# Two edits to the mixer of a two-layer hybrid decoder: scale and offset of the spatial gate's norm moved behind its matrix product, and six buffers in place of two for the convolution's results

## The chip, the cores and the metric

One Trainium2 chip, all 8 of its cores. Each core computes one of the 8 batch elements with the same program, and no core reads another's data. The metric is the device time of the slowest core in microseconds (us); lower is better.

## What is computed

Two layers on x of 2048 positions by 1024 channels. In each, RMSNorm(x) @ W_in gives the inputs of four groups of 256 channels, then W_out, a gated feed-forward net with a causal convolution of width 3 and a gated embedding follow. Two of the four groups matter here:

```python
def spatial_gating(z, ln_g, ln_b, ws, bs):          # group B
    u, v = jnp.split(jax.nn.gelu(z), 2, axis=-1)
    v = layer_norm(v, ln_g, ln_b)                   # (v - mean) * rstd * g + b over 256 channels
    v = v.reshape(B, S // c, c, nh, -1)             # chunks of c = 128 positions, nh = 4 heads
    w = ws * jnp.tril(jnp.ones((c, c), ws.dtype))
    s = jnp.einsum("hij,bnjhd->bnihd", w, v) + bs.T[None, None, :, :, None]
    return u * s.reshape(B, S, -1)

def conformer_conv(z, dw_w, dw_b, ...):             # group C
    a, g = jnp.split(z, 2, axis=-1)
    y = causal_dwconv(a * jax.nn.sigmoid(g), dw_w, dw_b)    # 31 taps, depthwise
    y = jax.nn.silu(layer_norm(y, ln_g, ln_b))
    return y @ pw_w + pw_b
```

Group A is block-sparse attention, group D differential attention.

## The kernel before

Activations are kept feature-major: channels on partitions, positions along the free axis, in NT = 4 tiles of 512 positions. The order of the work is written out by hand: `mixer_order()` (from line 468) makes one list of tokens per layer, BODY, and each engine walks it in order (`pe_token`, `act_token`, `dve_token`, `pool_token`) and does its part of each token. SyncE issues its DMAs in an order of its own (`sp_mixer`, line 2039 on). Every engine is in order, so a wait holds back all that stands behind it in its list.

A layer's mixer has two parts. The first part (`first`) runs the projections of attention group A (`proj`, `rot`, `vp`), the gate's v and u (`gv`, `u`) and the convolution's inputs (`cga`). The second part runs the attention in four phases, ("a",0), ("d",0), ("a",1), ("d",1), one step per 128 keys. Between the steps stand filler tokens: the projections of the next phase, the convolution (`dc`, `cy`, `diag`) in phase ("d",0), the convolution's norm in phase ("d",1). Two rings hand out PSUM banks: `ring_early` deals banks 0 to 5 in turn in the first part and goes on where it stopped in the next layer; `ring_fill` deals banks 6 and 7 to the fillers. The scores of attention use the pairs (0,1) and (2,3). A bank is taken again only when its last reader has ended.

**The gate's norm.** ScalarE writes gelu(v) as `vgl`, 16 chunks of 128x256. VectorE takes mean and variance (`gv`, lines 1619 and 1621), ScalarE makes rstd (`rsd`), VectorE makes -mean*rstd (`nmr`, line 1627). Token `gl` n then normalizes chunk n in three steps on three engines through four f32 buffers VT: ScalarE scales and shifts by rstd and nmr (line 1300), VectorE multiplies by the gain (line 1633), GpSimd adds the offset and writes `vgl` back (line 1914). Tokens gl 0 to 7 stand in tile 3 ahead of `("u", 3, 1)`, gl 8 to 15 among the `cga` tokens. Ahead of gl 0 stands `wsb`: VectorE masks the four gate matrices (line 1693). Token `mm` t, cc multiplies the chunks of a tile with the masked matrices (line 1004), VectorE adds the bias `gb` (line 1701) into `mixed`, and GpSimd multiplies by u (line 1910). The last of `mm` in the first part is (2,1); the first scores follow.

**The convolution.** The 256 channels are 8 groups g of 32. Token `dc` g (three parts of three matrix products, line 1016) fills a bank of `ring_fill`, token `cy` g copies it with the bias to one of two bf16 buffers in `stmp` (line 1711), and SyncE stores it with four DMAs (line 2092) to `catT` in its final order. The buffer is g % 2:

```python
if g >= 2:
    e.wait_ge(*st_cy[g % 2].at(l, g - 2))
```

so `cy` g waits on VectorE until the store of group g - 2 has landed. `diag` g + 3 (line 1644) follows. The first readers of the stored result are the tokens `lq` (GpSimd, line 1927) and `l0` (TensorE, line 1029) in phase ("d",1); they wait in `cy_landed` for the stores.

**Other traffic.** Token `pc` on GpSimd (every sixth attention step) issues a DMA that casts a block of a feed-forward weight from f32 to bf16 in HBM (lines 1879 to 1885); GpSimd waits for nothing to issue it. SyncE also loads the tables of the rotary embedding (line 2037) at the phase changes.

Of the kernel before, what the change touches and what calls it, by code (L numbers as in the profile page):

```python
# [91 lines left out]
def _host_params(inp):  # L92
    vd = np.stack([np.stack([_fm(inp[k][l], 8) for k in ("pre_mix_norm", "post_mix_norm", "pre_ffn_norm", "post_ffn_norm", "pe_gate_norm")], 1) for l in range(L)], 1)
    vg = np.stack([np.stack([_fm(inp[k][l], 2) for k in ("conv_dw_b", "conv_ln_g", "conv_ln_b", "conv_pw_b", "out_norm_a", "out_norm_b", "out_norm_c")], 1) for l in range(L)], 1)
# [16 lines left out]
    glnb = np.stack([np.stack([np.broadcast_to(np.asarray(inp[k][l], np.float32)[None, :], (128, 256)) for k in ("gmlp_ln_g", "gmlp_ln_b")], 1) for l in range(L)], 0)  # L111
# [7 lines left out]
    return np.ascontiguousarray(pv.astype(np.float32)), np.ascontiguousarray(glnb), gb, wsT, np.ascontiguousarray(wph.reshape(128, L * 288))  # L119
# [54 lines left out]
def build(known=None):  # L174
# [13 lines left out]
    glnb_d = din("glnb", [L, 128, 2, 256])  # L188
# [18 lines left out]
    with es:  # L207
# [25 lines left out]
        vg = PVv("vg", L * 7 * 2).rearrange("p (l v c) -> p l v c", l=L, v=7)  # L233
# [28 lines left out]
        glnb = tile_(ph, "glnb_sb", 512).rearrange("p (v d) -> p v d", v=2)  # L262
# [108 lines left out]
        st_cy = [sig("st_cy%d" % i) for i in range(2)]  # L371
# [17 lines left out]
        vnm = sig("act_vnorm")  # L389
# [5 lines left out]
        ofin, lamd, qms, wsm, bnst, vln, smx, vone, lnb = [sig(n) for n in ("dve_ofin", "dve_lam", "dve_qm", "dve_ws", "dve_bn", "dve_vln", "dve_smix", "dve_vone", "dve_lnbias")]  # L395
# [4 lines left out]
        vadd = sig("pool_vadd")  # L400
# [4 lines left out]
        VT = [vtmp] + [sq[i].bitcast(F32) for i in range(3)]  # L405
        cyo = [stmp.bitcast(BF16)[:, 0:512], stmp.bitcast(BF16)[:, 512:1024]]
# [56 lines left out]
        def mixer_order():  # L463
# [5 lines left out]
            for t in range(NT):  # L469
# [577 lines left out]
        def pe_token(e, l, tok, ring, tail=False):  # L1047
# [198 lines left out]
        def act_token(e, l, tok):  # L1246
# [48 lines left out]
            if kind == "gl":  # L1295
                n = a[0]
                e.wait_ge(*lnb.at(l, n // 8))
                if n >= 4:
                    e.wait_ge(*vadd.at(l, n - 4))
                e.activation(out=VT[n % 4], in_=vgl[:, n, :], func=AF.Identity, scale=rsd[:, n:n + 1], bias=nmr[:, n:n + 1]).then_inc(*vnm.tick(l, n))  # L1300
# [328 lines left out]
        def dve_vln(e, l, n):  # L1629
            if n == 0:  # L1630
                e.wait_ge(*ld_g.at(l))
# [14 lines left out]
        def dve_token(e, l, tok):  # L1646
# [39 lines left out]
            if kind == "wsb":  # L1686
# [5 lines left out]
                for h in range(4):  # L1692
                    e.tensor_tensor(out=wsb[:, h, :], in0=wsf[:, h, :], in1=TRIL, op=ALU.mult).then_inc(*wsm.tick(l, h))
            if kind == "mm":
# [6 lines left out]
                e.tensor_tensor(out=mixed(t, cc), in0=PS.of("mm", l, t, cc), in1=gb[:, cc, :], op=ALU.add).then_inc(*smx.tick(l, t, cc))  # L1701
            if kind == "diag":
                dve_diag(e, l, *a)
            if kind == "cy":
                g = a[0]
                e.wait_ge(*dconv.at(l, g))
                if g >= 2:
                    e.wait_ge(*st_cy[g % 2].at(l, g - 2))
                else:
                    e.wait_ge(*mixm.at(l, NT - 1, 1))  # L1710
                e.tensor_scalar(out=cyo[g % 2], in0=PS.of("dc", l, g), scalar1=dwb[:, l, g:g + 1], scalar2=None, op0=ALU.add).then_inc(*cyc.tick(l, g))
# [175 lines left out]
        def pool_token(e, l, tok):  # L1887
# [151 lines left out]
        def sp_mixer(e, l):  # L2039
# [6 lines left out]
            e.dma_start(out=glnb, in_=glnb_d[l]).then_inc(*ld_g.tick16(l, 0))  # L2046
# [133 lines left out]
def _prep_inputs(inp):  # L2180
    cmat, cf, ind = _host_consts()
    pv, glnb, gb, wsT, wph = _host_params(inp)
# [3 lines left out]
    shared = dict(cmat=cmat, cf=cf, ind=ind, pv=pv, glnb=glnb, gb=gb, wsT=wsT, wph=wph)  # L2186
# [26 lines left out]
```

## Time and profile before

| what | us |
|---|---|
| runs of the kernel | 2523.7, 2332.83, 2487.56 (median 2487.56) |
| profiled execution, its own time | 2329.49 |
| its span, first to last instruction, slowest core | 2327.9 |
| spans of the eight cores | 2311.0 to 2327.9 (cores 1 and 7: 2327.9) |
| TensorE / VectorE / ScalarE / GpSimd busy in the span | 2020.9 / 1356.8 / 1314.5 / 956.5 |

The span is from the first to the last instruction of a core; the execution's own time is 1.6 us longer. An engine is busy while an instruction of it runs; TensorE is also counted busy when its clock is at half rate. The profile is of one execution, and rows are of core 1 where no other core is named.

### The profile page before, as it was taken

To read this page: it belongs to the slowest core of one execution; us is meant where nothing else is said; L and a number is where in the kernel's file an instruction comes from. 1 tells how busy PE (TensorE), PEld (TensorE's weight loads), DVE (VectorE), ACT (ScalarE), POOL (GpSimd) and SP (SyncE) were. 2 spreads that over 40 slices of the span, in tenths; PEclk is the share of its full clock that TensorE was granted. 3 is DMA by queue.
4 is the path that set the end of the run, shared out by engine and by line. 5 is a ranking of instruction groups with operands and counts; after the bars stand their busy time and mean duration, and the time that the engine had idled before them with its cause. 6 is when DMAs were issued, how large, how long until landed. Compare 5 with 4: busy or idle time off the path is not lost.

```text
span 2327.9 us, 44587 instructions; the slowest of 8 cores (2311.0 to 2327.9 us)
## 1 busy us (share of the span) xinstructions
PE 2020.9 (87%) x13408; PEld 1009.2 (43%) x13408; DVE 1356.8 (58%) x2141; ACT 1314.5 (56%) x2126; POOL 956.5 (41%) x978
## 2 busy tenths in 40 slices
PE   5987858679999999999889877786899999999998
PEld 2544535344344444444345544453444443444443
DVE  5673523753776837566676644246357677374746
ACT  5745546686664627364454646567757464373623
POOL 4452303433672616262616433134276363161613
PEclk9999979989999999999999989898999999999999
DMA  8435553622354454443553446265214644544426
GB/s 202 118 62 83 89 69 68 122 73 82 98 176 142 136 172 141 141 147 108 153 149 69 76 82 95 44 91 106 101 53 137 183 135 149 164 139 142 145 85 195
DMA packets 87266, 274.69 MB, mean 118 GB/s; under 512 B 26784, under 2 KB 28704, under 8 KB 83392
## 3 DMA queue, kind: packets, MB, share of 16 engines
q1 hardware_dynamic: 73888, 214.45, 28.8%
q0 software_dynamic: 13152, 57.38, 16.6%
q8 instruction: 123, 2.02, 0.4%
q14 instruction: 103, 0.84, 0.1%
HBM read 306.09 MB, written 57.67 MB: 156 GB/s over the span
## 4 chain that ended last, share of the span: by engine, by line
PE 50%; issue 12%; DVE 11%; POOL 9%; ACT 8%; DMA 8%; SPq 1%; DVEq 0%; ACTq 0%; POOLq 0%
PE psp L1144 12%; PE psp L1154 11%; PE psp L940 5%; PE psp L1133 4%; POOL yt L1947 4%; PE psp L877 3%; ACT P L1236 3%; PE psp L961 3%; POOL fT L1960 3%; DMA catT<-stmp 3%; PE psp L862 2%; DVE tap L1774 2%; PE psp L1165 2%; PE psp L899 2%; DMA wdns<-wdn_s 2%
## 5 line engine op out<-in xcount | busy, mean ns | idle before, releaser
L1144 PE MATMUL psp<-hT_sb,wups 128*128 128x512 bf16 x2816 | 627.6, 379 | 21.6 <-DVE tap L1776 15.3
L1236 ACT ACTIVATE P<-psp 128x1024 bf16<-128x1024 f32 x480 | 414.8, 893 | 193.7 <-PE psp L940 91.4
L1144 PEld LDWEIGHTS psp<-hT_sb,wups 128*128 128x128 bf16 x2816 | 270.3, 98 | 363.4 <-issue 48.4
L1154 PE MATMUL psp<-fT,wdns 128*128 128x512 bf16 x1408 | 314.3, 379 | 7.0 <-DMA wdns<-wdn_s 3.5
L1774 DVE SCALAR_TENSOR_TENSOR tap<-psp,pv_sb,tap 128x511 f32<-128x511 f32 x352 | 262.5, 746 | 79.5 <-ACT tap L1446 67.5
L1446 ACT ACTIVATE tap<-psp,pv_sb 128x512 f32<-128x512 f32 x352 | 269.0, 775 | 36.3 <-PE psp L1144 33.5
L1776 DVE SCALAR_TENSOR_TENSOR tap<-psp,pv_sb,tap 128x510 f32<-128x510 f32 x352 | 263.5, 749 | 38.1 <-DVE tap L1774 1.8
L940 PE MATMUL psp<-Qm,Kd 128*128 128x512 bf16 (+3 forms) x640 | 192.9, 374 | 78.8 <-ACT P L1236 75.7
L1960 POOL TENSOR_TENSOR fT<-tap 128x512 bf16<-128x512 f32 x176 | 225.9, 1285 | 54.8 <-ACT tap L1451 54.2
L1371 ACT ACTIVATE sq<-psp 128x512 bf16<-128x512 f32 x128 | 76.1, 596 | 288.8 <-PE psp L1154 250.9
L1766 DVE TENSOR_SCALAR yt<-psp,pv_sb 128x512 f32<-128x512 f32 x96 | 72.0, 750 | 278.5 <-ACT sq L1371 278.5
L1947 POOL TENSOR_TENSOR yt<-yt,rsY 128x512 f32<-128x512 f32 x128 | 170.5, 1337 | 125.5 <-ACT rsY L1376 125.5
L1154 PEld LDWEIGHTS psp<-fT,wdns 128*128 128x128 bf16 x1408 | 136.8, 98 | 176.6 <-issue 15.8
L1980 POOL TENSOR_TENSOR tap<-tap,corr 128x4 f32<-128x4 f32 x132 | 35.2, 266 | 426.1 <-DVE tap L1776 426.1
L961 PE MATMUL psp<-vD,P 128*128 128x65 bf16 x2176 | 126.0, 201 | 28.0 <-DVE ods L1596 25.3
L877 PE MATMUL psp<-hT_sb,ws 128*128 128x512 bf16 x512 | 133.4, 392 | 18.1 <-ACT zb L1216 5.2
L961 PEld LDWEIGHTS psp<-vD,P 128*128 128x128 bf16 x2176 | 109.6, 103 | 89.5 <-issue 55.3
L1952 POOL TENSOR_TENSOR x<-x,yt 128x512 f32<-128x512 f32 x104 | 139.0, 1336 | 17.6 <-POOL yt L1947 8.5
L1451 ACT ACTIVATE tap<-tap 128x512 f32<-128x512 f32 x176 | 110.4, 628 | 52.8 <-POOL tap L1980 52.5
L1165 PE MATMUL psp<-hT_sb,wgs 128*128 128x512 bf16 x512 | 122.6, 381 | 17.4 <-DMA wgs<-wgt_s 7.5
L1760 DVE SCALAR_TENSOR_TENSOR hT_sb<-x,pv_sb,rsX 128x512 bf16<-128x512 f32 x160 | 132.7, 864 | 2.7 <-ACT rsX L1376 2.7
L1133 PE MATMUL psp<-catT,ws 128*128 128x512 bf16 x512 | 115.4, 379 | 1.1 <-issue 1.1
(191 smaller groups left out, 2835.2 us busy)
## 6 DMA issues: line engine op xcount, KB each, us to landing
wups<-wup_s SPq DMA_DIRECT2D x176, 512.0 KB, 3.3
wdns<-wdn_s SPq DMA_DIRECT2D x64, 704.0 KB, 4.5
wup_s<-w_up POOLq DMA_DIRECT2D x44, 512.0 KB, 9.7
wgs<-wgt_s SPq DMA_DIRECT2D x32, 512.0 KB, 5.1
wdn_s<-w_down POOLq DMA_DIRECT2D x16, 704.0 KB, 12.4
ws<-w_in POOLq DMA_DIRECT2D x40, 256.0 KB, 6.1
xst<-xT SPq DMA_DIRECT2D x16, 512.0 KB, 14.8
x<-xT SPq DMA_DIRECT2D x4, 2048.0 KB, 8.7
```

Of the source, the lines that this page charges most:

```text
L877: i = e.matmul(PS.of("proj", *key), lhsT=W(g, c, kind)[:, kc, :], rhs=hT[:, kc, sl(t)], start=kc == 0, stop=kc == 7)
L940: i = e.matmul(pair[:, m, c0:512], lhsT=keys[:, kt * 128:(kt + 1) * 128], rhs=q[:, c0:512], start=True, stop=jd < 0)
L961: i = e.matmul(tok_all(PS.of("O", l, *unit, m), h, j), lhsT=p_slot(st)[:, m, j * 128:(j + 1) * 128], rhs=v_and_one(g, kt, h), start=kt == ...
L1133: i = e.matmul(pair[:, dd, :], lhsT=W("o", 2 * db + dd)[:, kc, :], rhs=catT[:, kc, sl(t)], start=kc == 0, stop=kc == 7)
L1144: i = e.matmul(pair[:, gi, :], lhsT=wups[n % 3][:, kc, gi, :], rhs=hT[:, kc, sl(t)], start=kc == 0, stop=kc == 7)
L1154: i = e.matmul(bank, lhsT=wdns[n % 2][:, j, :], rhs=fT[:, j, :], start=j == 0, stop=j == NJ - 1)
L1236: e.activation(out=p_slot(st)[:, :, c0:512], in_=PS.of("s", l, *st)[:, :, c0:512], func=AF.Exp, scale=0.125 if st[0] == "a" else DSCALE).t ...
L1446: e.activation(out=tap[TAP_AT[key]][:, gi, :], in_=ps, func=AF.Identity, scale=fcw[:, l, jj, 2:3], bias=fcb[:, l, jj:jj + 1]).then_inc(*ut ...
L1774: e.scalar_tensor_tensor(out=tp[:, gi, 1:512], in0=ps[:, 0:511], scalar=fcw[:, l, jj, 1:2], in1=tp[:, gi, 1:512], op0=ALU.mult, op1=ALU.ad ...
L1776: e.scalar_tensor_tensor(out=tp[:, gi, 2:512], in0=ps[:, 0:510], scalar=fcw[:, l, jj, 0:1], in1=tp[:, gi, 2:512], op0=ALU.mult, op1=ALU.ad ...
L1947: e.tensor_tensor(out=yc, in0=yc, in1=rsY, op=ALU.mult).then_inc(*ymul.tick(l, grp, t, c))
L1960: e.tensor_tensor(out=fT[:, j, :], in0=tp[:, 0, :], in1=tp[:, 1, :], op=ALU.mult).then_inc(*fmul.tick(l, t, j))
```

## The change

`gl` n becomes one VectorE instruction in place, vgl = vgl * rstd + nmr; its steps on ScalarE and GpSimd go, and so do VT and the load of gain and offset (`glnb`; an unnamed tile keeps the memory layout). Gain and offset, one value per channel, act behind the product: s = g * (W v') + b * rowsum(W) + bs. A new token `wr` behind `("u", 3, 1)` takes one bank of `ring_early`, computes the row sums by a product of a matrix of ones with the masked matrices, and adds b times them into `gb` with four VectorE instructions. `mm` then scales its result by g and adds `gb` in one instruction. The convolution's results get six buffers: two in `stmp`, two in `lnd`, two in `ocp`.

```diff
-        VT = [vtmp] + [sq[i].bitcast(F32) for i in range(3)]
-        cyo = [stmp.bitcast(BF16)[:, 0:512], stmp.bitcast(BF16)[:, 512:1024]]
+        cyo = [b.bitcast(BF16) for b in (stmp[:, 0:256], stmp[:, 256:512], lnd[:, 0, 0:256], lnd[:, 0, 256:512], ocp[:, 0, 256:512], ocp[:, 1, 256:512])]
...
                 first += [("u", t, 1)]
+                if t == 3:
+                    first += [("wr",)]
...
         def pe_mix(e, l, ring, t, cc):
-                e.wait_ge(*vadd.at(l, n))
+                e.wait_ge(*vnm.at(l, n))
...
         def cy_landed(e, l):
-            e.wait_ge(*st_cy[0].at(l, 6))
-            e.wait_ge(*st_cy[1].at(l, 7))
+            for g in range(2, 8):
+                e.wait_ge(*st_cy[g % 6].at(l, g))
...
+            if kind == "wr":
+                bank = pe_take(e, ("wr", l), ring.take(), (gbd, l, 3))
+                e.wait_ge(*wsm.at(l, 3))
+                e.matmul(bank, lhsT=ONES, rhs=wsb.rearrange("p h i -> p (h i)"), start=True, stop=True).then_inc(*wrow.tick(l))
...
-            if kind == "gl":
-                ...
-                e.activation(out=VT[n % 4], in_=vgl[:, n, :], func=AF.Identity, scale=rsd[:, n:n + 1], bias=nmr[:, n:n + 1]).then_inc(*vnm.tick(l, n))
...
         def dve_vln(e, l, n):
-            e.wait_ge(*vnm.at(l, n))
-            e.tensor_tensor(out=VT[n % 4], in0=VT[n % 4], in1=glnb[:, 0, :], op=ALU.mult).then_inc(*vln.tick(l, n))
+            e.wait_ge(*lnb.at(l, n // 8))
+            e.tensor_scalar(out=vgl[:, n, :], in0=vgl[:, n, :], scalar1=rsd[:, n:n + 1], scalar2=nmr[:, n:n + 1], op0=ALU.mult, op1=ALU.add).then_inc(*vnm.tick(l, n))
+
+        def dve_gate_bias(e, l):
+            e.wait_ge(*wrow.at(l))
+            rows = PS.of("wr", l)
+            for h in range(4):
+                r, cc = own_rows(h % 2), h // 2
+                e.scalar_tensor_tensor(out=gb[r, cc, :]..., in0=rows[r, h * 128:(h + 1) * 128].unsqueeze(1).broadcast_to([64, 4, 128]), scalar=vg[r, l, 8, cc:cc + 1], in1=gb[r, cc, :]..., op0=ALU.mult, op1=ALU.add).then_inc(*gbd.tick(l, h))
...
-                e.tensor_tensor(out=mixed(t, cc), in0=PS.of("mm", l, t, cc), in1=gb[:, cc, :], op=ALU.add).then_inc(*smx.tick(l, t, cc))
+                e.wait_ge(*gbd.at(l, 3))
+                e.scalar_tensor_tensor(out=mixed(t, cc), in0=PS.of("mm", l, t, cc), scalar=vg[:, l, 7, cc:cc + 1], in1=gb[:, cc, :], op0=ALU.mult, op1=ALU.add).then_inc(*smx.tick(l, t, cc))
...
-                if g >= 2:
-                    e.wait_ge(*st_cy[g % 2].at(l, g - 2))
+                if g >= 6:
+                    e.wait_ge(*st_cy[g % 6].at(l, g - 6))
...
-                e.tensor_scalar(out=cyo[g % 2], in0=PS.of("dc", l, g), ...)
+                e.tensor_scalar(out=cyo[g % 6], in0=PS.of("dc", l, g), ...)
...
-            if kind == "gl":
-                n = a[0]
-                e.wait_ge(*vln.at(l, n))
-                e.tensor_tensor(out=vgl[:, n, :], in0=VT[n % 4], in1=glnb[:, 1, :], op=ALU.add).then_inc(*vadd.tick(l, n))
...
-            e.dma_start(out=glnb, in_=glnb_d[l]).then_inc(*ld_g.tick16(l, 0))
```

## Rows read from the trace of the kernel before

**Rows 1.** The page's costliest group: busy us, mean ns | idle before, releaser.

```profile
L1144 PE MATMUL psp<-hT_sb,wups 128*128 128x512 bf16 x2816 | 627.6, 379 | 21.6 <-DVE tap L1776 15.3
```

**Rows 2.** Chain that ended last, layer 0's store: start, duration (us), what.

```profile
293.11 30.38 DMA catT<-stmp
...
324.80 2.72 PE psp L1016 x6
```

**Rows 3.** Timeline of TensorE around that store: start, duration, what [idle before <-releaser].

```profile
324.80 2.72 PE L1016 MATMUL psp<-yph,diag 128*128 128x512 bf16 x6 [21.51 <-DVE stmp L1711]
```

**Rows 4.** Timeline of layer 1 at the same place, all engines.

```profile
1465.45 0.75 DVE L1711 TENSOR_SCALAR stmp<-psp,pv_sb 128x512 bf16<-128x512 f32 x1 [18.68 <-DMA catT<-stmp]
1466.67 2.72 PE L1016 MATMUL psp<-yph,diag 128*128 128x512 bf16 x6 [19.17 <-DVE stmp L1711]
```

**Rows 5.** Waits over the span, us, times: core 7's two, then the copy's on core 3.

```profile
PE psp L1016 <- DVE stmp L1711: 40.3, 2, 20.2
DVE stmp L1711 <- DMA catT<-stmp: 39.3, 2, 19.7
...
  DMA catT<-stmp: 45.1, 2
```

**Rows 6.** Windows: busy PE, PEld, DVE, ACT, POOL, then granted clock, DMA share, GB/s.

```profile
303.50:324.80 21.30, 0.00 (x1) 0.03 (x2) 1.22 (x2) 0.72 (x1) 0.00 (x0) 0.62 0.84 108
324.80:329.40 4.60, 4.60 (x25) 2.04 (x26) 0.80 (x1) 0.88 (x1) 0.00 (x0) 0.55 0.12 29
1466.60:1471.00 4.40, 4.33 (x18) 1.89 (x19) 0.87 (x1) 0.61 (x1) 0.00 (x0) 0.50 0.13 30
```

**Rows 7.** Timelines: GpSimd's casts ahead of the stall; the first reader of the stores.

```profile
290.96 2.46 POOL L1881 DMA_DIRECT2D wup_s<-w_up  x5
...
424.65 0.38 PE L1029 MATMUL psp<-catT,cmat_sb 128*128 128x512 bf16 x1
```

**Rows 8.** DMA queues from 280 to 330 us: packets, MB, share of 16 engines.

```profile
q0 software_dynamic: 400, 4.46, 73.7%
```

**Rows 9.** Lines and timeline: prices of the gate's instructions and their nearest kin.

```profile
L1570 DVE TENSOR_SCALAR Qm<-Qd,cf_sb x64: 338/346/1390, 188.9 to 1597.7; 128x512 bf16<-128x512 bf16 x64
L1774 DVE SCALAR_TENSOR_TENSOR tap<-psp,pv_sb,tap 128x511 f32<-128x511 f32 x352 | 262.5, 746 | 79.5 <-ACT tap L1446 67.5
188.94 1.64 DVE L1570 TENSOR_SCALAR Qm<-Qd,cf_sb 128x512 bf16<-128x512 bf16 x2
189.16 1.27 POOL L1860 TENSOR_TENSOR Qd<-t 128x512 bf16<-128x512 f32 x1 [4.27 <-DVE t L1510]
```

**Rows 10.** Timeline of layer 0, first part: the masked matrices and TensorE's idles.

```profile
100.18 0.90 DVE L1693 TENSOR_TENSOR wsb<-wsf,cf_sb 128x128 bf16<-128x128 f32 x4
106.46 1.89 PE L862 MATMUL psp<-hT_sb,ws 128*128 128x512 bf16 x8 [1.50 <-ACT catT L1281]
110.20 0.62 PE L1004 MATMUL psp<-wsb,vgl 128*64 128x128 bf16 x8 [1.86 <-ACT sg L1288]
111.35 3.61 PE L862 MATMUL psp<-hT_sb,ws 128*128 128x512 bf16 x16 [0.52 <-DVE catT L1685]
```

**Rows 11.** Timeline of layer 1, the same place.

```profile
1245.47 13.98 PE L862 MATMUL psp<-hT_sb,ws 128*128 128x512 bf16 x64
1247.83 1.83 DVE L1693 TENSOR_TENSOR wsb<-wsf,cf_sb 128x128 bf16<-128x128 f32 x4
1260.65 3.61 PE L862 MATMUL psp<-hT_sb,ws 128*128 128x512 bf16 x16 [0.60 <-DVE catT L1685]
```

**Rows 12.** First scores: TensorE's wait in layer 0, its start in layer 1, VectorE there.

```profile
133.35 0.38 PE L940 MATMUL psp<-Qa,Kaug 128*128 128x512 bf16 x1 [2.43 <-DVE lnd L1701]
1280.44 0.38 PE L940 MATMUL psp<-Qa,Kaug 128*128 128x512 bf16 x1 [0.22 <-issue]
1281.48 0.68 DVE L1701 TENSOR_TENSOR lnd<-psp,gb_sb 128x512 f32<-128x512 f32 x1
```

**Rows 13.** Window: granted clock behind that wait in layer 0 (columns as in Rows 6).

```profile
135.00:137.60 2.60, 2.60 (x10) 1.07 (x9) 1.92 (x14) 1.04 (x2) 1.77 (x2) 0.50 1.04 166
```

More of the change, by code:

```diff
@@ L93, in _host_params @@
     vd = np.stack([np.stack([_fm(inp[k][l], 8) for k in ("pre_mix_norm", "post_mix_norm", "pre_ffn_norm", "post_ffn_norm", "pe_gate_norm")], 1) for l in range(L)], 1)
-    vg = np.stack([np.stack([_fm(inp[k][l], 2) for k in ("conv_dw_b", "conv_ln_g", "conv_ln_b", "conv_pw_b", "out_norm_a", "out_norm_b", "out_norm_c")], 1) for l in range(L)], 1)
+    vg = np.stack([np.stack([_fm(inp[k][l], 2) for k in ("conv_dw_b", "conv_ln_g", "conv_ln_b", "conv_pw_b", "out_norm_a", "out_norm_b", "out_norm_c", "gmlp_ln_g", "gmlp_ln_b")], 1) for l in range(L)], 1)
     wph = np.zeros((4, 32, L, 8, 9, 4), np.float32)
@@ L110, in _host_params @@
     pv = np.concatenate([vd.reshape(128, -1), vg.reshape(128, -1), dwb.reshape(128, -1), fcw.reshape(128, -1), fcb.reshape(128, -1), gsub.reshape(128, -1), lamv], axis=1)
-    glnb = np.stack([np.stack([np.broadcast_to(np.asarray(inp[k][l], np.float32)[None, :], (128, 256)) for k in ("gmlp_ln_g", "gmlp_ln_b")], 1) for l in range(L)], 0)
     bs = np.asarray(inp["gmlp_bs"], np.float32)
@@ L126, in _pv_layout @@
     o = 0
-    for name, n in (("vd", L * 5 * 8), ("vg", L * 7 * 2), ("dwb", L * 8), ("fcw", L * 44 * 3), ("fcb", L * 44), ("gsub", L), ("lamv", L * 4 * 32)):
+    for name, n in (("vd", L * 5 * 8), ("vg", L * 9 * 2), ("dwb", L * 8), ("fcw", L * 44 * 3), ("fcb", L * 44), ("gsub", L), ("lamv", L * 4 * 32)):
         PV_OFF[name] = o
@@ L187, in build @@
     wph_d = din("wph", [128, L * 288])
-    glnb_d = din("glnb", [L, 128, 2, 256])
     gb_d = din("gb", [L, 2, 128, 512])
@@ L370, in build @@
         ld_y = [sig("ld_y%d" % i) for i in range(2)]
-        st_cy = [sig("st_cy%d" % i) for i in range(2)]
+        st_cy = [sig("st_cy%d" % i) for i in range(6)]
         ld_up = [sig("ld_up%d" % i) for i in range(3)]
@@ L388, in build @@
         tabs, lame, gel, tnh, ln2, lsg = [sig(n) for n in ("act_sin", "act_lam", "act_gelu", "act_tanh", "act_ln2", "act_lsig")]
-        vnm = sig("act_vnorm")
+        vnm = sig("dve_vnorm")
+        wrow = sig("pe_wrow")
+        gbd = sig("dve_gb")
         ycp_a, utap, hsave, ggl, pth = [sig(n) for n in ("act_ycp", "act_utap", "act_halo", "act_ffgelu", "act_ptanh")]
@@ L394, in build @@
         dss, dnm, tev = [sig(n) for n in ("dve_dsum", "dve_dnorm", "dve_tokev")]
-        ofin, lamd, qms, wsm, bnst, vln, smx, vone, lnb = [sig(n) for n in ("dve_ofin", "dve_lam", "dve_qm", "dve_ws", "dve_bn", "dve_vln", "dve_smix", "dve_vone", "dve_lnbias")]
+        ofin, lamd, qms, wsm, bnst, smx, vone, lnb = [sig(n) for n in ("dve_ofin", "dve_lam", "dve_qm", "dve_ws", "dve_bn", "dve_smix", "dve_vone", "dve_lnbias")]
         dia, glu, cyc, cst, lz, pwc = [sig(n) for n in ("dve_diag", "dve_glu", "dve_conv", "dve_cstat", "dve_lz", "dve_pw")]
@@ L1629, in dve_vln @@
         def dve_vln(e, l, n):
-            if n == 0:
-                e.wait_ge(*ld_g.at(l))
-            e.wait_ge(*vnm.at(l, n))
-            e.tensor_tensor(out=VT[n % 4], in0=VT[n % 4], in1=glnb[:, 0, :], op=ALU.mult).then_inc(*vln.tick(l, n))
+            e.wait_ge(*lnb.at(l, n // 8))
[5 more added lines that the diff above has]
+                r, cc = own_rows(h % 2), h // 2
+                e.scalar_tensor_tensor(out=gb[r, cc, :].rearrange("p (s i) -> p s i", s=4), in0=rows[r, h * 128:(h + 1) * 128].unsqueeze(1).broadcast_to([64, 4, 128]), scalar=vg[r, l, 8, cc:cc + 1], in1=gb[r, cc, :].rearrange("p (s i) -> p s i", s=4), op0=ALU.mult, op1=ALU.add).then_inc(*gbd.tick(l, h))
         def dve_diag(e, l, g):
@@ L1693, in dve_token @@
                     e.tensor_tensor(out=wsb[:, h, :], in0=wsf[:, h, :], in1=TRIL, op=ALU.mult).then_inc(*wsm.tick(l, h))
+            if kind == "wr":
+                dve_gate_bias(e, l)
             if kind == "mm":
@@ L1706, in dve_token @@
                 e.wait_ge(*dconv.at(l, g))
-                if g >= 2:
-                    e.wait_ge(*st_cy[g % 2].at(l, g - 2))
+                if g >= 6:
+                    e.wait_ge(*st_cy[g % 6].at(l, g - 6))
                 else:
                     e.wait_ge(*mixm.at(l, NT - 1, 1))
-                e.tensor_scalar(out=cyo[g % 2], in0=PS.of("dc", l, g), scalar1=dwb[:, l, g:g + 1], scalar2=None, op0=ALU.add).then_inc(*cyc.tick(l, g))
+                e.tensor_scalar(out=cyo[g % 6], in0=PS.of("dc", l, g), scalar1=dwb[:, l, g:g + 1], scalar2=None, op0=ALU.add).then_inc(*cyc.tick(l, g))
             if kind == "l0":
@@ L2091, in sp_conv_out @@
                 dst = catT[rows, 4 + g // 4, :].rearrange("p (t r m) -> p t r m", t=NT, r=4)[:, :, r, :]
-                e.dma_start(out=dst, in_=cyo[g % 2][32 * r:32 * r + 32, :].rearrange("p (t m) -> p t m", t=NT)).then_inc(*(st_cy[g % 2].tick16(l, g) if r == 3 else st_cy[g % 2].tick16(l, g, r)))
+                e.dma_start(out=dst, in_=cyo[g % 6][32 * r:32 * r + 32, :].rearrange("p (t m) -> p t m", t=NT)).then_inc(*(st_cy[g % 6].tick16(l, g) if r == 3 else st_cy[g % 6].tick16(l, g, r)))
         def sp_x(e, l, t):
@@ L2181, in _prep_inputs @@
     cmat, cf, ind = _host_consts()
-    pv, glnb, gb, wsT, wph = _host_params(inp)
+    pv, gb, wsT, wph = _host_params(inp)
     x = np.asarray(inp["x"], np.float32)
@@ L2185, in _prep_inputs @@
     pos = np.asarray(inp["positions"], np.int32)
-    shared = dict(cmat=cmat, cf=cf, ind=ind, pv=pv, glnb=glnb, gb=gb, wsT=wsT, wph=wph)
+    shared = dict(cmat=cmat, cf=cf, ind=ind, pv=pv, gb=gb, wsT=wsT, wph=wph)
     for k in ("w_pe_proj", "conv_pw_w"):
```

11 lines of the change are left out of this document (3 added, 8 removed).

## Prediction

> **What bounds the kernel now.** I read the page first. TensorE has most of the span, and its costliest group, 627.6 us, belongs to the feed-forward net and waits for 21.6 us in all [rows 1]; the change doesn't touch it. So the question is what TensorE loses in the mixer, and that is read from the chain of waits. There the longest piece of layer 0 is not work but a DMA: one store of the convolution's results takes 30.38 us to land, and the next piece is TensorE's next product [rows 2]. The timeline shows that TensorE stood still for 21.51 us ahead of it and names VectorE's copy of a convolution result as what ended that [rows 3]. Layer 1 repeats it: VectorE waits 18.68 us for the DMA, TensorE 19.17 us for VectorE [rows 4]. On core 7, the other slowest core, the two add up to 39.3 us for VectorE and 40.3 us for TensorE [rows 5]; the sum goes by core 7. The windows show what the stall is. In it TensorE, VectorE, ScalarE and GpSimd together are busy for 2 us of 21.3, while the DMA engines are at 0.84; and for some 4.5 us behind it TensorE runs at a mean granted clock of 0.55 and 0.50, which is its lower level of 1.2 GHz for nearly all of it [rows 6]. It is `cy` 3 waiting for the store of group 1. That store shares the DMA engines with the weight casts, of which GpSimd issues five within 2.5 us because nothing holds it back [rows 7]; between 280 and 330 us the casts take 73.7% of the DMA engines' time [rows 8].
>
> **Part 1: six buffers.** `cy` 2 to 5 now wait for no store; `cy` 6 and 7 wait for groups 0 and 1, issued at least five groups earlier. Removed is VectorE's wait, 39.3 us on core 7. TensorE's 40.3 us don't go whole: the copy and the handover behind it (1465.45 to 1466.67 in layer 1) stay, and only TensorE's own last products cover a part of them [rows 4]. The slow clock behind the stall goes too, as TensorE is at full clock ahead of it: 4.6 us at 0.55 and 4.4 us at 0.50 lose 4.6*0.45 + 4.4*0.50 = 4.3 us [rows 6]. Bounds: the clock may dip anyway (0) or ScalarE's exponentials may hold the pace there (2); upward, core 3's two waits are 45.1 us, 5.8 more than core 7's [rows 5], so another execution may have that much more to give. Nothing is added: the instruction is the same, and `lnd` and `ocp` are free then. What is late next? Each later store still shares the engines with the casts. Its first reader is a product at 424.65 us [rows 7], 100 us behind the stall and about 70 us behind the last store. Both move forward together by the 23 us saved, so the cover stays.
>
> By the Trainium skill (DMA: Bandwidth & Descriptors, Queues, rings and completion order) a DMA engine takes turns between its queues packet by packet. The rows agree: 400 cast packets on 16 engines in 50 us at 73.7% are 1.5 us each, so small pieces of a store that each stand behind one add up to the 30 us seen. That rule would let stores keep on being slow for as long as casts are queued, which is the second rival's case.
>
> **Part 2: the gate's norm, what goes.** Per layer 16 instructions each on ScalarE and GpSimd go, and 16 on VectorE are replaced by cheaper ones. In layer 0 ScalarE's part of them is what TensorE waits for: it idles 1.50, 1.86 and 0.52 us there [rows 10]; in layer 1 only 0.60 us [rows 11]. These 4.5 us go. The load of 256 KB that goes is on no path.
>
> **Part 2: what comes.** The new product `wr` waits for the masked matrices, and TensorE is in order, so the six blocks of eight `cga` products queue behind it. Layer 0: the masks end at 101.1 us [rows 10]. TensorE reaches `wr` long before: layer 1 shows 64 products in 13.98 us, 0.218 each [rows 11], and layer 0's seven blocks before the idle of 1.50 us end at 104.96 [rows 10], so the first began at 92.8, `wr` comes up at 96.2 and idles 4.9 us. `wr` itself takes up to the 0.38 of a single product (0.35) [rows 12]. Then 48 products, 10.5 us, and eight small ones, 0.35 to 0.62 [rows 10], bring the next `cga` block to 101.1 + 0.1 + 0.35 + 10.5 + 0.35 = 112.4 against 111.35 now: +1.0 us. An idle of 2.43 us in layer 0 was followed by 2.6 us at a granted clock of 0.50 [rows 12, 13]; one of 4.8 us should do so too, +1.3 us. Layer 1: the masks end at 1249.66, the 16 products at 1248.96; the idle is 0.8, and the same sum gives 1249.66 + 11.3 = 1260.9 against 1260.65: +0.2 us.
>
> VectorE must be in time for that. Eight `gl` cost 0.15 to 0.35 us each by the nearest row, twice as wide at 0.34 [rows 9]; I take 0.25, 2 us. The four additions into `gb` are 512 elements wide from PSUM, 0.75 us each singly by the nearest row [rows 9]: 3 us (half of that if only half the partitions counted, 6 if the repeated reading ran at half speed; the row with the same source and width is nearest). Layer 0: 101.1 + 2 + 3 = 106.1; the first `cga` pair's products end at 101.5 + 16*0.218 = 105.0, so VectorE's step for it, an instruction or so, ends near 107; TensorE needs that bank only at 112. So 5 us of cover stand over both prices, and it holds the 6 too. `gl` has a dear end: the same instruction took up to 1.39, and two took 1.64 us in place of 0.7 beside a GpSimd addition [rows 9]; eight at 1.39 are 11 us, 9 over my figure and 4 over the cover, so up to 4 us a layer. GpSimd's own share of `gl` has just gone, so I take none. The `mm` step goes from 0.68 [rows 12] to 0.75 [rows 9], eight times 0.07, inside the 3.9 us that TensorE takes for a `cga` pair and its small products [rows 10].
>
> By the Trainium skill (SBUF — State Buffer, SBUF: two separate sides) VectorE's fast modes and GpSimd exclude each other at a shared port, which speaks against moving `gl` to that form. By that rule the slow pair above is the rule at work, and the trace agrees; the sum would be 8 us higher if GpSimd were busy through both blocks of `gl`.
>
> **Part 2: the ring.** `wr` takes one more bank, so all later ones shift. Counting takes: layer 0 has 62 now, so the last `mm` of the first part lies in bank 1 and the first scores, pair (0,1), wait for VectorE to read it, 2.43 us [rows 12]; layer 1 has 58 more, that `mm` lies in bank 5, and the scores don't wait (0.22) [rows 12]. Afterwards there are 63 and 59: layer 0 gets bank 2, layer 1 bank 1. The wait changes layers. Layer 0's scores then follow the VectorE step one earlier, 0.6 us sooner, and the slow clock behind may go (0 to 1.3, take 0.65): -1.2 us. Layer 1's scores follow VectorE's step that ends at 1282.16: by layer 0's gap 0.5 us later, plus 0.2 and 0.2 for the shifts above, 1283.0 in place of 1280.44. VectorE's next `mm` bounds what comes after, so I count 1.9 of these 2.6 us, and half a slow clock, 0.65: +2.6 us.
>
> **The sum.** Entry, layer 0: 1.0 + 1.3 - 1.2 = +1.1; layer 1: 0.2 + 2.6 = +2.8; together 3.9 us (bounds: -2, if no clock dips and the waits are hidden, to +12, with the dear `gl` twice). The 4.5 us of idle that go are inside these figures. Span: 2327.9 - 39.3 - 4.3 + 3.9 = 2288.2; with 1.6 us around it 2290. That is 1.7% under the profiled execution's 2329.5. The median of the runs shown, 2487.56, and the 2523.7 lie far above it; 2332.83 agrees with the profile within 0.2%, and I forecast for that level.
>
> **Rivals.** (A) *More than the stall comes back.* If core 3's longer waits are the typical ones (5.8 us more) and the entry costs nothing, 2290 - 5.8 - 3.9 = 2280, below 2283, which is 2% under 2329.5. For it: the waits differ by core, and VectorE, ScalarE and GpSimd all get lighter. Against it: the slowest cores have the short waits, and `wr` binds TensorE to VectorE by count. Two per cent is about what a measurement of this kernel can tell from no change.
>
> (B) *The wait comes back at the readers of the stores; slower.* If the later stores each need 30.4 us one after another, six more end at 323.5 + 6*30.4 = 506 us; the first reader, now at 424.65 and 23 us earlier then, would wait some 100 us a layer, 2290 + 200 = 2490. It decides from 20 us a layer on, where the gain is gone. For it: the casts stay queued, and no buffer wait slows the issue. Against it: right behind the stall the DMA share is 0.12 [rows 6], so the queued casts are few and the stores run side by side.
>
> (C) *The DMA is hidden anyway.* If another wait stands right behind the store, such as VectorE's for its products, the stall only shrinks, say by half: 2290 + 20 = 2310. Against it: in the stall no engine works, so nothing else was late.
>
> **Chances.** My forecast 0.71; A 0.18; B 0.03; C 0.08. The forecast and C lie within 2%, 0.79 less 0.01 for a forecast that runs over; so faster 0.19, same 0.78, slower 0.03. The range takes the forecast's bounds and the near parts of A and C: most of the upper bound of the entry (+8) and half of the clock term (+2) and some of C give 2304; A's 5.8 us, no entry cost and a little more give 2278.
>
> **What would show it.** In the changed profile the copies of convolution results wait for no DMA, no stretch near 300 or 1440 us has all engines idle, and TensorE's idle before a convolution product is under 1 us. A 4 to 5 us idle before the `wr` product in layer 0, under 1 us in layer 1; the next `cga` block near 112.4; the first scores unstalled or nearly so in layer 0 and some 2 us late in layer 1. I am wrong if the product after `cy` 3 still waits, if TensorE waits before the convolution norm's first product, or if the entry of either layer costs over 6 us.

## The result, and the profile after

The changed kernel takes 2297.71 us (median of 4 runs, the lowest 2296.23), and its profiled run took 2298.35 us, with a span of 2296.8 (before: 2329.5 and 2327.9). Against the kernel before the ratio is 0.9855, with a 95% interval of 0.9831 to 0.9879. (On some runs the cores of a die had a lower clock throughout; they are in the medians, not in any ratio.) The gain is 1.45%, about 34 us of 2330. It is under 2%, but six times the half-width of its interval, so it is a gain and not "no change".

The page's costliest group is as it was in [rows 1], 627.7 for 627.6 us:

```profile
L1148 PE MATMUL psp<-hT_sb,wups 128*128 128x512 bf16 x2816 | 627.7, 379 | 20.8 <-DVE tap L1783 14.0
```

The first place to look is the copy of convolution results, now line 1718. This is the view of that line on core 7, the slowest core, as in [rows 5]:

```profile
L1718 DVE TENSOR_SCALAR stmp<-psp,pv_sb x8: 739/750/752, 284.6 to 1458.5; 128x512 bf16<-128x512 f32 x8
L1718 DVE TENSOR_SCALAR lnd<-psp,pv_sb x4: 751/751/751, 297.8 to 1431.5; 128x512 bf16<-128x512 f32 x4
L1718 DVE TENSOR_SCALAR ocp<-psp,pv_sb x4: 751/751/752, 309.0 to 1446.3; 128x512 bf16<-128x512 f32 x4
its engine sat idle before it (us, times) until:
  PE psp L1016: 34.8, 12
  DMA catT<-stmp: 9.5, 2
who waited for it (us, times):
  PE psp L911: 5.0, 2
  PE psp L1016: 1.4, 2
```

VectorE waited 39.3 us for stores before; 9.5 us are left. TensorE's 40.3 us of waiting for the copy are 1.4. The windows show the same stretch at work (columns: busy PE, PEld, DVE, ACT, POOL, granted clock, DMA share, GB/s), to be held against [rows 6]. Second comes the stretch behind the new product's wait in layer 0, and last two behind the first scores of layer 1:

```profile
300.00:329.00 29.00, 25.81 (x277) 14.68 (x275) 9.65 (x17) 21.81 (x25) 0.00 (x0) 1.00 0.85 105
102.50:105.10 2.60, 2.53 (x7) 0.96 (x8) 2.60 (x9) 0.81 (x3) 0.00 (x0) 0.50 0.95 143
...
1264.30:1266.90 2.60, 2.42 (x25) 1.34 (x26) 1.15 (x6) 1.02 (x1) 2.51 (x4) 0.80 0.73 88
1266.90:1269.50 2.60, 2.60 (x10) 1.19 (x9) 1.01 (x10) 0.90 (x2) 0.86 (x1) 0.54 1.19 206
```

The DMA share is 0.85 for 0.84, but TensorE is busy for 25.8 of 29 us and at full clock, where it stood still before. The DMA work didn't get less; work was put beside it.

What the gate part costs is in TensorE's timeline of core 7 (start, duration, what, [idle before <- releaser]), which answers to [rows 10 to 12]:

```profile
102.57 0.59 PE L1080 MATMUL psp<-wsb,cmat_sb 128*128 128x512 bf16 x1 [4.89 <-DVE wsb L1697]
102.95 11.71 PE L862 MATMUL psp<-hT_sb,ws 128*128 128x512 bf16 x48
...
136.43 0.38 PE L940 MATMUL psp<-Qa,Kaug 128*128 128x512 bf16 x1 [1.91 <-DVE catT L1689]
...
1231.12 0.38 PE L1080 MATMUL psp<-wsb,cmat_sb 128*128 128x512 bf16 x1 [0.73 <-DVE wsb L1697]
1231.35 10.52 PE L862 MATMUL psp<-hT_sb,ws 128*128 128x512 bf16 x48
...
1264.34 0.38 PE L940 MATMUL psp<-Qa,Kaug 128*128 128x512 bf16 x1 [2.60 <-DVE lnd L1708]
```

The row-sum product waits 4.89 us in layer 0 and 0.73 in layer 1. The same 48 products behind it take 11.71 us there and 10.52 here, as the clock was at 0.50 for 2.6 us. The first scores' wait has moved to layer 1. VectorE's new steps in layer 0:

```profile
101.52 0.90 DVE L1697 TENSOR_TENSOR wsb<-wsf,cf_sb 128x128 bf16<-128x128 f32 x4
102.34 2.14 DVE L1629 TENSOR_SCALAR vgl<-vgl,rsd,nmr 128x256 bf16<-128x256 bf16 x8
104.38 3.09 DVE L1637 SCALAR_TENSOR_TENSOR gb_sb<-psp,pv_sb,gb_sb 64x512 f32<-64x512 f32 x4
```

Eight `gl` are 2.14 us (0.27 each) and the four additions 3.09 us (0.77 each). Half the partitions made them no cheaper, and the repeated reading made them no dearer.

**What came back** has two forms. The first is the 9.5 us above. The view of the stores' line on core 7 shows how long they took:

```profile
L2094 SPq DMA_DIRECT2D catT<-lnd x16: 585/640/14603, 298.6 to 1450.8; - x16
...
DMA to landing us min/median/max: 1.9/2.4/39.6
```

One store took 39.6 us to land, for 30.38 on the chain of before ([rows 2]) and 33.5 for the longest on any core there, and one issue alone held SyncE's queue for 14.6 us (before, none over 1.7). GpSimd's and SyncE's timelines of that stretch:

```profile
293.93 2.46 POOL L1888 DMA_DIRECT2D wup_s<-w_up  x5
```

```profile
285.48 10.90 SPq L2094 DMA_DIRECT2D catT<-stmp  x8
298.65 30.66 SPq L2094 DMA_DIRECT2D catT<-lnd  x8
329.41 5.37 SPq L2094 DMA_DIRECT2D catT<-ocp  x8
```

The last of the casts lands at 327.1. The stores of groups 0 to 2, whose issue begins at 285.5, 293.5 and 298.6, have landed at 327.4, 328.5 and 329.3; that of group 3 isn't issued until 326.7, as SyncE's queue is held. So a store's landing isn't so long after its issue: it comes when the burst of casts is through. I took both landings from the records of all cores and both layers. In 32 of 32 cases, before and after, the store of group 1 lands 0.3 to 1.4 us after the burst's last cast. In one of 16 cases before and four of 16 after, the store of group 0 is caught as well. Three of those four are the cores whose copies still wait: core 0 for 8.4 us, core 4 for 3.8, core 7 for 9.5. On the fourth the copy comes just after the landing.

This wait is VectorE's and not TensorE's. The window of core 7's longest (9.15 us), columns as above:

```profile
318.30:327.50 9.20, 8.96 (x101) 5.17 (x102) 0.05 (x2) 7.02 (x8) 0.00 (x0) 1.00 0.60 99
```

VectorE stands still, and TensorE is busy for 8.96 of 9.2 us at full clock. By the marks used further down (the kernel's exponentials), the stretch that holds the wait, from exponential 105 to 120 of layer 0, takes 17.3 us on core 7 and 17.3 on core 0, for 17.1 and 17.2 before; core 4's, in layer 1, takes 16.7 as before. So the waits that came back have no price that shows.

By the Trainium skill (DMA: Bandwidth & Descriptors, Queues, rings and completion order) the increment that reports a transfer lands only after every earlier write of its DMA engine, also those of other queues. The landings just behind the last cast agree with it, as they do with the turns taken packet by packet that the prediction weighed; no run here tells the two apart.

The second form is a pause of TensorE that waits for nothing the profile shows. The longest, on core 1, with a window inside it and one behind it, and the DMA queues inside it:

```profile
369.58 0.28 PE L961 MATMUL psp<-vA,P 128*128 128x65 bf16 x4
375.88 1.03 PE L940 MATMUL psp<-Qa,Kaug 128*128 128x512 bf16 x2 [6.01 <-issue]
```

```profile
369.50:375.50 6.00, 0.37 (x6) 0.16 (x3) 0.00 (x0) 1.02 (x1) 0.00 (x0) 0.73 0.80 119
376.00:382.00 6.00, 5.58 (x49) 3.69 (x49) 2.08 (x5) 2.40 (x3) 2.69 (x4) 0.74 0.00 0
```

```profile
q0 software_dynamic: 60, 0.70, 78.6%
q8 instruction: 1, 0.02, 1.0%
```

All engines stand still for 6 us but for one ScalarE instruction (1.02 us), while the casts' queue (q0) holds 78.6% of the DMA engines and one packet of instructions comes in. Six of eight cores have such pauses of over 1.5 us, 2.2 to 6.0 us a core; before, none has one. By the Trainium skill (Runtime: NRT & Kernel Launch, Instruction fetch mechanics) an engine's sequencer fetches its code in blocks of 16 KiB by its own DMA queue. The packet of 0.02 MB agrees. The records of all runs say more: the profiles of this document hold 56 pauses of over 1.5 us, and in every one TensorE goes on 0.7 to 1.6 us after the end of such a packet, though the packets come 6 to 17 us apart (core 1, 285 to 391 us). So TensorE waits for its instructions, as far as timing can show it; no run changed the instructions. The pauses do have a price: in the same stretch from exponential 105 to 120 the cores with no pause over 0.5 us in it (0, 6 and 7) take 17.2 to 17.3 us, and core 5, with one of 2.2 us, takes 21.1.

### The profile page after: what moved, and what is told of

Read it like the earlier page. It is cut to its first block, busy times and chain, and to the rows that moved or that the text cites. A ratio compares the mean times of both kernels' runs of the same rounds, so it can differ in the third digit from the quotient of the medians.

```text
span 2296.8 us, 44561 instructions; the slowest of 8 cores (2276.5 to 2296.8 us)
## 1 busy us (share of the span) xinstructions
PE 2019.6 (88%) x13410; PEld 1009.2 (44%) x13410; DVE 1351.3 (59%) x2149; ACT 1297.6 (56%) x2094; POOL 932.5 (41%) x946
## 4 chain that ended last, share of the span: by engine, by line
PE 54%; issue 12%; DVE 11%; POOL 9%; ACT 8%; DMA 5%; DVEq 0%; ACTq 0%; SPq 0%; POOLq 0%
PE psp L1148 14%; PE psp L1158 11%; PE psp L940 5%; PE psp L1137 4%; POOL yt L1950 3%; PE psp L877 3%; PE psp L961 3%; PE psp L862 3%; POOL fT L1963 3%; ACT P L1240 2%; PE psp L1169 2%; PE psp L899 2%; DVE tap L1781 2%; DMA wdns<-wdn_s 2%; DMA xst<-xT 1%
## 5 line engine op out<-in xcount | busy, mean ns | idle before, releaser
L1148 PE MATMUL psp<-hT_sb,wups 128*128 128x512 bf16 x2816 | 627.7, 379 | 20.8 <-DVE tap L1783 14.0
L1502 DVE TENSOR_TENSOR t<-zb,rope 128x512 f32<-128x512 bf16 x64 | 47.4, 742 | 120.2 <-ACT zb L1220 97.0
## 6 DMA issues: line engine op xcount, KB each, us to landing
xst<-xT SPq DMA_DIRECT2D x16, 512.0 KB, 14.6
```

Of the source, the lines that this page charges most:

```text
L1148: i = e.matmul(pair[:, gi, :], lhsT=wups[n % 3][:, kc, gi, :], rhs=hT[:, kc, sl(t)], start=kc == 0, stop=kc == 7)
```

## The experiments

My theory after the result: the stall was worth what was forecast, the gate part costs 3 to 6 us, and both the store waits and the pauses come from GpSimd's casts being issued in a bunch. The rivals: that the pauses have another cause, that the gate part is free, or that some buffers more would have done it. Ratios are to the kernel before, with 95% intervals.

**1. Six buffers alone** (the kernel before, and only `cyo`, `st_cy` and the waits of the change).

```
-        st_cy = [sig("st_cy%d" % i) for i in range(2)]
+        st_cy = [sig("st_cy%d" % i) for i in range(6)]
```

> The kernel before with the six buffers alone. Theory (the gate's part costs some us, mostly TensorE's wait for the masked matrices and the moved wait of the first scores): ratio to before 0.983, some 40 us less, so 4 to 6 us under the changed kernel's 2298. Rival (the six buffers themselves gave less than the stall, the gate's part is free): 0.9855, 2298, like the changed kernel. In both, TensorE has no idle of 20 us before a convolution product; VectorE's copy may still wait for a store by up to 10 us at groups 6 and 7.

Measured: 0.9829 [0.9805, 0.9853]. Copies wait for stores on core 4 alone (3.8 us), and six cores have pauses of 2.4 to 5.1 us. That is what the theory said (0.983). The pauses don't need the gate part.

**2. The gate part alone** (the changed kernel with two buffers).

```
-                if g >= 6:
-                    e.wait_ge(*st_cy[g % 6].at(l, g - 6))
+                if g >= 2:
+                    e.wait_ge(*st_cy[g % 2].at(l, g - 2))
```

> The changed kernel with the two old buffers for the convolution's results, so the gate's part alone. Theory: 3 to 5 us over before, ratio 1.001 to 1.002; TensorE idles 4.9 us before the row-sum product in layer 0, the first scores of layer 1 start some 2 us late, the two store stalls of 20 us stand as before. Rival (the gate's part is free or gains): ratio 0.998 to 1.000.

Measured: 1.0028 [1.0012, 1.0043], which is +6.5 us (2.8 to 10). The gate part is a loss, and a larger one than expected (1.001 to 1.002). A part of it may be the stores: the copies wait 44.8 us a core in the mean, for 41.5 before. Three cores have a pause, of 2.2 to 2.5 us, so the pauses don't need the buffers either. The copies' line on core 7, still with both of its waits:

```profile
L1718 DVE TENSOR_SCALAR stmp<-psp,pv_sb x16: 740/751/752, 278.7 to 1486.9; 128x512 bf16<-128x512 f32 x16
its engine sat idle before it (us, times) until:
  PE psp L1016: 43.2, 12
  DMA catT<-stmp: 43.2, 2
```

**3. Eight buffers** (two more in `sg`, no copy waits for a store of its layer).

```
-                if g >= 6:
-                    e.wait_ge(*st_cy[g % 6].at(l, g - 6))
...
+                e.tensor_scalar(out=cyo[g], in0=PS.of("dc", l, g), ...
```

> The changed kernel with eight buffers (two more in sg), so that no copy waits for a store. Theory (the store wait that came back at groups 6 and 7 costs what the profile shows on cores 0, 4 and 7, 4 to 9 us): those cores lose it, the slowest core gets 2 to 5 us faster, 2294. Rival (the wait stands beside other waits, or the cores without it are as slow): 2298, ratio to before 0.985 to 0.986.

Measured: 0.9821 [0.9796, 0.9846]. The copies' waits are zero on every core, and five cores still have pauses of 1.6 to 2.8 us. The step from 0.9855 is 8 us, but the two intervals overlap, and the mean span of the eight profiled cores falls by 1.8 us (2287.7 to 2285.9): more buffers help a little at most.

**4. The row sums in bank 7**, so that the ring of banks doesn't shift.

```
-                bank = pe_take(e, ("wr", l), ring.take(), (gbd, l, 3))
+                bank = pe_take(e, ("wr", l), (7,), (gbd, l, 3))
```

> The changed kernel with the row sums in bank 7 in place of a bank of the early ring, so that all other banks are dealt as in the kernel before. Theory of the ring: layer 1's first scores start without a wait (about 2 us sooner against the step ahead of them), layer 0's wait of 2.4 us is back; together 1 us less, hardly to be seen in the time and plain in the timeline. Rival (the first scores wait for VectorE whatever the bank): both layers' starts stay as in the changed kernel.

Measured: 0.9828 [0.9808, 0.9848]. The first scores wait 2.6 us in layer 0 and 0.3 in layer 1, as in the kernel before (2.43 and 0.22, [rows 12]). So the shift is what moved that wait. The ratio lies 6 us under the changed kernel's where 1 us was expected; the intervals overlap, so the time doesn't tell.

**5. The row sums later**, after the second pair of `cga` blocks.

```
-                if t == 3:
-                    first += [("wr",)]
...
+                if n == 1:
+                    first.append(("wr",))
```

> The changed kernel with the row-sum product behind the second pair of convolution input blocks in place of ahead of the first, where the masked matrices are long ready. Theory (TensorE's idle of 4.9 us in layer 0 and 0.7 in layer 1 is a wait for VectorE's masks, and costs time): the product waits under 0.5 us, the scores of layer 0 start 1 to 3 us sooner, ratio to before 0.9845. Rival (ScalarE and VectorE are late there anyway, so that the idle only moves to the next bank): starts unchanged, 0.9855.

Measured: 0.9818 [0.9795, 0.9841]. `wr` waits 0.0 us in both layers, and layer 0's attention starts 5.6 us sooner (mean of eight cores). The first scores stay at 1.9 and 2.6 us. The late place has no price that shows. Its ratio is under the expected 0.9845. Experiments 3, 4 and 5 all lie 6 to 9 us under the changed kernel's 0.9855 with intervals that overlap its own, so that 0.9855 may stand a few us too high.

**6. Spread casts, two buffers** (the kernel before, and GpSimd issues each precast only once the scores six attention steps after the last one's are done).

```
         def pool_precast(e, l, n):
+            if n <= NJ + 12:
+                e.wait_ge(*score.at(l, *ATT[max(0, 6 * n - 2)]))
```

> The kernel before, two buffers, with each weight cast held by GpSimd until the scores of two attention steps earlier are done, so that casts no longer come in bunches. Theory (a store takes 30 us because five or more queued casts share the DMA engines with it): the copies' wait of 40 us falls under 10 us with two buffers, ratio 0.983 to 0.987. Rival (the store is slow by its own small pieces, or by loads from SyncE's queue): the wait stays over 30 us, ratio 0.998 to 1.005.

Measured: 0.9817 [0.9803, 0.9832], with two buffers and without the gate part. One wait of GpSimd is worth as much as six buffers (0.9829), and more than the theory had (0.983 to 0.987). The copies' waits fall to 2.9 us a core in the mean; one core has a pause of 3.8 us, late in layer 1. On core 7 the longest landing falls from 29.7 to 11.9 us; the lines of the copies and of the stores there:

```profile
  DMA catT<-stmp: 6.4, 1
...
DMA to landing us min/median/max: 1.9/5.2/11.9
```

**7. Eight buffers, bank 7 and the late place together.**

```
-                bank = pe_take(e, ("wr", l), ring.take(), (gbd, l, 3))
+                bank = pe_take(e, ("wr", l), (7,), (gbd, l, 3))
...
+                e.tensor_scalar(out=cyo[g], in0=PS.of("dc", l, g), ...
```

> Eight buffers, row sums in bank 7, and their product behind the second pair. Theory (the three terms are separate places of TensorE's wait and add up: 3 us from the last store waits, 2 to 3 from the ring, 2 from the masks): ratio to before 0.980 to 0.981, 2286. Rival (the slowest of eight cores is set by TensorE's waits for its own instructions and by DMA noise): 0.982 as either alone.

Measured: 0.982 [0.9805, 0.9834], no better than 3, 4 or 5 alone. The rival's figure: the three don't add up in the time. Seven of eight cores have pauses, 1.5 to 5.5 us each. In the profiled run the slowest core, 2295.6 us for a mean of 2278.6, is core 6, which has the 5.5, so a part of the gain may be lost there.

**8. The same with spread casts.**

```
         def pool_precast(e, l, n):
+            if n <= NJ + 12:
+                e.wait_ge(*score.at(l, *ATT[max(0, 6 * n - 2)]))
```

> The same with the casts held as in the paced kernel before. Theory (TensorE's pauses of 2 to 6 us that wait for nothing in the profile are its instruction loads behind the casts): these pauses over 1.5 us are gone on all cores near 320 and 370 us, and the time falls by 2 to 4 us more, ratio 0.979. Rival (the pauses have another cause, or held casts land late for the feed-forward net's first weights): pauses stay, or TensorE waits for the weights at its first block, and the time is the same or longer.

Measured: 0.977 [0.9753, 0.9787], with a lowest time of 2279.81 us. It is the fastest of all, 20 us under the changed kernel. No copy waits, and one pause of 2.2 us is left on one core.

**9. The change as it is, with spread casts** (the edit of 6 in the changed kernel).

```
         def pool_precast(e, l, n):
+            if n <= NJ + 12:
+                e.wait_ge(*score.at(l, *ATT[max(0, 6 * n - 2)]))
```

> The change as it is, and GpSimd spreads its weight casts: each waits for the scores six attention steps after the one before it. Theory (the bunched casts are the cause both of the store waits that are left and of TensorE's pauses that wait for nothing the profile shows): copies of convolution results wait under 4 us for a store on every core, at most two of eight cores have a pause of TensorE over 1.5 us without a releaser, and the time is 0.979 to 0.981 of the kernel before, 10 us or more under the changed kernel's 0.9855. Rival (the pauses come from something else, or pacing only moves them): 0.984 to 0.986.

Measured: 0.9814 [0.98, 0.9827]. No copy waits on any core, and one pause of 1.6 us is left, so the waits went as the theory says; the ratio lies 0.0004 over the theory's span and under the rival's. The copies' idle and the stores on core 7, then core 1 at the place of its pause:

```profile
  PE psp L1016: 41.5, 14
...
DMA to landing us min/median/max: 1.9/4.8/7.8
```

```profile
368.37 1.02 PE L877 MATMUL psp<-hT_sb,ws 128*128 128x512 bf16 x4 [0.43 <-DVE vD L1522]
369.23 0.59 PE L940 MATMUL psp<-Qa,Kaug 128*128 128x512 bf16 x2
369.66 0.66 PE L961 MATMUL psp<-vA,P 128*128 128x65 bf16 x16
```

The DMA queues there, from 362 to 376 us, are nearly as full (71.6%, and 82.7% in the changed kernel) and bring a packet of instructions too, yet TensorE doesn't stop. So a load of this size alone doesn't stop TensorE. That the number of casts queued at once does is the reading that fits, from one place on one core.

```profile
q0 software_dynamic: 225, 1.64, 71.6%
q8 instruction: 1, 0.02, 0.4%
```

**10. Six buffers and spread casts, without the gate part.**

```
-        st_cy = [sig("st_cy%d" % i) for i in range(2)]
+        st_cy = [sig("st_cy%d" % i) for i in range(6)]
...
+                e.wait_ge(*score.at(l, *ATT[max(0, 6 * n - 2)]))
```

> The kernel before with six buffers and with the spread casts, without the gate part. With two buffers and spread casts the ratio was 0.9817, and copies still waited 3 to 10 us on four cores. Theory (buffers and spacing cure the same wait, so they don't add up): 0.978 to 0.980, that is 4 to 8 us under the two-buffer version, and no wait of a copy over 4 us. Rival A (they add up): 0.966 or less. Rival B (the buffers do nothing once the casts are spread): 0.9815 to 0.983.

Measured: 0.9786 [0.9772, 0.98]. No copy waits; two cores have a pause, of 3.4 and 3.9 us, late in layer 1. The theory holds: two cures of one wait, 7 us apart from two buffers (0.9817) and far from adding up. It is also 6.5 us under 9, which differs by the gate part alone; that is the same 0.0028 as in 2.

**11. The gate part alone, late and in bank 7** (two buffers).

```
-                if t == 3:
-                    first += [("wr",)]
...
+                bank = pe_take(e, ("wr", l), (7,), (gbd, l, 3))
```

> The gate part alone (two buffers), with the row-sum product after the second pair of gate products and in bank 7. The gate part as changed, alone, was 1.0028 of the kernel before. Theory (its whole loss is the two waits at its entry, TensorE's 4.9 us for the masked matrices in layer 0 and the first scores' 2.6 us in layer 1): with both gone it is 0.996 to 0.999. Rival (the loss lies elsewhere, in heavier steps of VectorE or in longer store waits): 1.001 or more.

Measured: 0.999 [0.9967, 1.0012], with pauses of 1.6 and 3.0 us on two cores. The point is at the theory's upper end, but the interval reaches the rival's 1.001, so this run doesn't decide alone. 8 against 9 does: with the casts spread, the late place, bank 7 and the two spare buffers (which no copy needs then) give 0.977 for 0.9814, 10 us, and these intervals don't meet. Placed well, the gate part is within noise of free: 0.999 here, and 0.977 against 0.9786 in 8 and 10.

## Why the prediction was right or wrong, by its own steps

To see where time went, the kernels' exponentials (line 1236 before, 1240 after; 240 a layer, counted from 0) serve as marks: the stretch from one mark to the same later mark is compared, mean of eight cores of the two profiled runs.

- **The stall was sized right.** I took 39.3 + 4.3 = 43.6 us. The stretches that hold it and what stands ahead of it (exponentials 60 to 105 of each layer) are 22.4 and 20.9 us shorter, 43.3 together. On core 7 alone they are 40.8 shorter, with a pause of 2.8 us inside. That core's wait was below the mean of the eight (39.3 for 41.5), so a little of the agreement with the mean is luck.
- **"`cy` 6 and 7 wait for groups 0 and 1, issued at least five groups earlier" failed as a reading, and cost nothing that shows.** The issue was that early, but I priced the store as a duration of 30 us counted from its issue. It is a date, the end of the cast burst, and the six buffers bring VectorE to `cy` 6 ahead of it: 9.5 us of wait on core 7, 8.4 and 3.8 on two more cores. The text had the cause in hand (the casts, 73.7% of the DMA engines, [rows 8]) and didn't ask when they end. That the wait didn't reach TensorE (8.96 of 9.2 us busy) was luck: no term weighed it.
- **"Nothing is added" failed, and this one cost.** TensorE's pauses, 2.2 to 6.0 us on six cores, stand in no term. Behind the stall, from exponential 105 of layer 0 to the layer's last, the cores lose 2.8 us in the mean: 4.3, 4.9, 4.3, 2.8 and 4.4 on cores 0, 1, 4, 5 and 6, which pause there, and 0.9 and 1.0 on cores 2 and 3, which don't; core 7, which has the store wait and a pause of 1.9 us, loses none. (From exponential 120 to 150, where that pause lies, it takes 48.5 us, but it took 48.7 before as well, where cores 0, 4 and 6 took 46.1; what held it there is open.) With bunched casts 41 of 72 profiled cores pause for over 1.5 us, with spread casts 5 of 32. Spreading gave 0.0041, some 10 us, and 6.0 us in the mean span (2287.7 to 2281.7).
- **The new product's wait** was 4.9 and 0.8 by forecast and is 4.89 and 0.73. The slow clock behind it, 1.3 us, is the 0.50 of the window. From the end of the masks (102.42) to the next `cga` block (114.93) are 12.5 us; 11.3 and 1.3 make 12.6. `gl` (0.25 taken, 0.27 measured) and the additions (0.75, 0.77) stayed behind their cover.
- **The ring** moved the wait as counted: 2.6 us in layer 1, and 1.9 left in layer 0, 0.5 less than before. (The "unstalled or nearly so" of my last paragraph didn't follow from the 0.6 us that this step takes off 2.43, and was wrong.) But "I count 1.9 of these 2.6 us, and half a slow clock" was too little. The clock behind it shows 0.80 and 0.54 in two windows of 2.6 us, 1.7 us lost, and the whole wait counts: 2.4 + 1.7 + 0.2 = 4.3 where I had 2.8. With layer 0 dearer too, the gate part is 6.5 us (2.8 to 10) for my 3.9. The point is 2.6 us off, inside the interval.
- **The entry's real price was hidden by my comparison with before.** I set TensorE's wait against ScalarE's idles that go, and called it 1.0. Both could go: the late place starts layer 0's attention 5.6 us sooner.
- **The sum.** Forecast 2290, measured 2297.71; the ratio makes it a gain of 34 us for my 39.5. The mean span of the eight cores falls by 34.0 us too (2321.7 to 2287.7), and it splits: 43.3 back in the stall's stretches, 2.8 lost behind it in layer 0, and 6.5 lost in all other stretches, which is what experiment 2 gives the gate part. Of the 5.5 us too many, 2.8 go to the step "nothing is added", and 2.6 to the gate part's term, 6.5 for my 3.9. The direction and the place stand.
- **"Two per cent is about what a measurement of this kernel can tell" was wrong.** The comparison tells 0.25%. A forecast of -1.7% was itself a forecast of a clear gain, and 0.78 for "same" contradicted it. The runs shown spread widely (2332.83 to 2523.7), but one of them agreed with the profiled execution within 0.2%, and I had used that for the level a paragraph earlier.
- **The rivals.** A fell: core 3's 45.1 us aren't typical (the mean of the eight cores is 41.5); there the burst had caught group 0's store as well. B (the wait comes back at the readers) fell in its place and size; its mechanism, stores slow for as long as casts are queued, is the one behind the 9.5 us at `cy` 6. C fell: TensorE was busy 25.8 of the 29 us.

What stays open: how the queued casts make a packet of instructions late, and why some cores pause and others don't; and whether the landing waits for the casts' writes or for their turns. A burst made longer would tell more; that wasn't tried.

## What to carry to other kernels

When a small transfer takes ten times its usual time, look at what is queued beside it and when that ends; more buffers in front of it don't make it land sooner, they let the engine that bounds the kernel work meanwhile. Ask of a wait that is left whether that engine waits too: 9.5 us of VectorE's cost nothing that showed here, 2 to 6 us of TensorE's did. One wait that spreads the weight casts, with two buffers, is worth as much as six buffers, and together with eight buffers and a well-placed row-sum product it brings the kernel to 0.977. And take the resolution of a measurement from runs that agree: a forecast of 1.7% needs its own chance of being seen.

## What the runs showed that was not expected

- The store of 32 KB pieces that lands in 1.9 us alone lands up to 39.6 us after its issue, always 0.3 to 1.4 us behind the last of the eight casts around it (32 of 32). The issue of one such store held SyncE's queue for 14.6 us.
- TensorE stops for 1.5 to 6.0 us without a releaser, on 41 of 72 profiled cores with bunched casts and on 5 of 32 with spread ones. In 56 of 56 such pauses it goes on 0.7 to 1.6 us after the end of a 16 KB packet of the instruction queue.
- A wait of TensorE was paid twice here: behind 4.89 us of idle the granted clock was 0.50 for 2.6 us, behind 2.60 us it was 0.80 and then 0.54.
- Half the partitions cost VectorE as much as all of them: four additions of 64x512 from PSUM took 3.09 us, 0.77 apiece.
